# Stick-breaking attention: the next pair's projection products dealt out in half and whole slabs

**Trace summary.** One profiled execution on the slowest core, in us unless ns is written; L12 is line 12 of the kernel. 1 busy time (PEld: TensorE's weight loads), 2 busy tenths in 40 slices (PEclk: granted clock), 3 DMA queues, 4 the chain that ended last, 5 costly groups with the idle time before them and its releaser, 6 DMA issues.

```text
span 1848.7 us, 31672 instructions
## 1 busy us (share of the span) xinstructions
PE 1706.7 (92%) x11808; PEld 1472.0 (80%) x11808; DVE 990.1 (54%) x1544; ACT 486.7 (26%) x979; POOL 866.4 (47%) x802
## 2 busy tenths in 40 slices
PE   6899997978999999897889999997997999999996
PEld 2587865856888887896888777774897999999995
DVE  3677315245726665776773776676404555554003
ACT  2201012021026662213223554454312111110001
POOL 0345420435574507483541333331363677777771
PEclk9899999988999999898996999996897999999997
DMA  7364410104220002131111111110121233333331
GB/s 265 100 204 138 151 57 0 46 23 136 69 80 2 1 24 80 48 89 46 36 34 34 40 41 46 45 46 23 37 89 57 68 91 91 88 87 90 88 94 54
DMA packets 208382, 131.33 MB, mean 71 GB/s; under 512 B 5246, under 2 KB 194206, under 8 KB 208174
## 3 DMA queue, kind: packets, MB, share of 16 engines
q1 hardware_dynamic: 208302, 130.21, 23.3%
HBM read 128.10 MB, written 2.10 MB: 70 GB/s over the span
## 4 chain that ended last, share of the span: by engine, by line
PE 81%; DVE 13%; ACT 3%; issue 2%; DMA 1%; SPq 0%; DVEq 0%; POOL 0%; ACTq 0%; POOLq 0%; PEldq 0%
PE ps L1849 20%; PE ps L1850 19%; PE ps L1852 19%; PE ps L2097 2%; PE ps L2368 2%; PE ps L2126 2%; PE ps L2309 2%; DVE sq L1119 1%; PE ps L1900 1%; PE ps L2019 1%; PE ps L2084 1%; PE ps L2345 1%; DVE hp L1151 1%; DVE seg L1600 1%; PE ps L1834 1%
## 5 line engine op out<-in xcount | busy, mean ns | idle before, releaser
L650 POOL TENSOR_SCALAR w_hi<-raw 128x512 fp32r<-128x512 f32 x370 | 297.4, 804 | 867.7 <-PE ps L1852 438.0
L652 POOL TENSOR_TENSOR w_lo<-raw,w_hi 128x512 fp32r<-128x512 f32 x370 | 523.5, 1415 | 30.8
L1849 PE MATMUL ps<-op_hi,w_hi 128*128 128x512 f32 x704 | 256.5, 364 | 19.8 <-DVE op_lo L1162 13.0
L1849 PE MATMUL ps<-xn_hi,w_hi 128*128 128x264 f32 x848 | 242.5, 305 | 12.4 <-ACT zs L969 3.1
L1850 PE MATMUL ps<-op_lo,w_hi 128*128 128x512 f32 x704 | 243.3, 362 | 0.0
L1850 PE MATMUL ps<-xn_lo,w_hi 128*128 128x264 f32 x848 | 228.6, 290 | 0.0
L1852 PE MATMUL ps<-op_hi,w_lo 128*128 128x512 f32 x704 | 211.0, 359 | 0.0
L1849 PEld LDWEIGHTS ps<-xn_hi,w_hi 128*128 128x128 f32 x848 | 163.7, 193 | 47.2 <-issue 38.1
L1849 PE MATMUL ps<-u_hi,w_hi 128*128 128x264 f32 x704 | 189.5, 289 | 8.5 <-DVE u_lo L1744 6.6
L1850 PE MATMUL ps<-u_lo,w_hi 128*128 128x264 f32 x704 | 188.7, 288 | 0.0
L1849 PEld LDWEIGHTS ps<-op_hi,w_hi 128*128 128x128 f32 x704 | 135.0, 192 | 61.6 <-DVE op_lo L1162 11.8
(11 more groups left out here) (339 smaller groups left out, 3065.6 us busy)
## 6 DMA issues: line engine op xcount, KB each, us to landing
raw<-in_w_in SPq DMA_DIRECT2D x45, 512.0 KB, 3.8
raw<-in_w_up SPq DMA_DIRECT2D x44, 512.0 KB, 3.8
ada_ring<-in_ada_w SPq DMA_DIRECT2D x16, 1024.0 KB, 6.2
raw<-in_w_in_ab SPq DMA_DIRECT2D x20, 512.0 KB, 3.9
raw<-in_w_in_c SPq DMA_DIRECT2D x20, 512.0 KB, 3.8
ada_first<-in_ada_w SPq DMA_DIRECT2D x4, 2048.0 KB, 17.4
raw<-in_w_out SPq DMA_DIRECT2D x16, 512.0 KB, 4.0
raw<-in_w_down SPq DMA_DIRECT2D x16, 512.0 KB, 4.0
```

The costliest lines, as they stand in the source:

```text
L650: steps(nc.gpsimd.tensor_scalar(hi, r, 1.0, 0.0, ALU.mult, ALU.add))
L652: nc.gpsimd.tensor_tensor(lo, r, hi.bitcast(F32), ALU.subtract)\
L1849: mm(o[:, 512 * b:512 * b + n], w_h[:, k, :], hi[:, k0 + k, c0:c0 + n], start=a, stop=False)
```

**Timings so far.**

| what | value |
|---|---|
| median of 3 runs | 1849.43 us (1846.41 to 1852.5) |
| profiled execution's own time | 1850.53 us |
| its span in the profile | 1848.7 us |
| TensorE matmul busy | 1706.7 us (92%) |
| TensorE weight load busy | 1472.0 us (80%) |
| VectorE busy | 990.1 us (54%) |
| ScalarE busy | 486.7 us (26%) |
| GpSimd busy | 866.4 us (47%) |
| share of TensorE in the chain that ended last | 81% |

**Reference program.**

```python
proj = xn @ w_in[l]                      # q, k, v are column ranges of it
...
def block(args):
    i, qi = args
    q_pos = i * Q_BLOCK + jnp.arange(Q_BLOCK)
    valid = (key_pos[None, :] < q_pos[:, None]) & (key_pos[None, :] >= pad)
    zlog = jnp.einsum('bqhd,bkhd->bhqk', qi, kp) * scale
    log_beta = jax.nn.log_sigmoid(zlog)
    log_keep = jnp.where(valid, log_beta - zlog, 0.0)
    after = lax.cumsum(log_keep, axis=3, reverse=True) - log_keep
    w = jnp.where(valid, jnp.exp(log_beta + after), 0.0)
    return jnp.einsum('bhqk,bkhd->bqhd', w, vp)
```

**Change tried.** The table of eighths per step is replaced. The total for an iteration stays 48, that is six slabs. Where before every step but two (1 and 10) held two, three or four eighths, the new table gives four eighths to steps 0, 8, 9 and 17 and eight to steps 3, 6, 12 and 15; the other ten steps hold none. The order within a step, `SB_TAKE`, the loads of the weights and every other engine's program are unchanged.

```diff
-        SB_CHUNKS = {0: 4, 2: 3, 3: 3, 4: 2, 5: 3, 6: 3, 7: 2, 8: 4, 9: 4,
-                     11: 3, 12: 3, 13: 2, 14: 3, 15: 3, 16: 2, 17: 4}
+        SB_CHUNKS = {0: 4, 3: 8, 6: 8, 8: 4, 9: 4, 12: 8, 15: 8, 17: 4}
```

**Predicted.** TensorE was taken to bound the head-pair loop; 5.5 us of new waits less 1.4 us saved made about 4 us a pair, over seven pairs 28 us, giving 1877 us, 8 times in 10 between 1857 and 1902.

**After the run.** The edit cost 3.8% of the run time.

The changed kernel took 1919.62 us (1917.79 to 1920.54, 4 runs) against 1850.26 us (1846.41 to 1852.5, 4 runs): a ratio of 1.0376, 95% interval 1.0356 to 1.0396, so 69 us slower. The time lies above the range that was given.

The account below looks back on a forecast made before the run.

Parts of the forecast that it names:

- TensorE is the limit: Loop over the eight head pairs: TensorE busy 35.57 of 36.5 us for one pair, VectorE 25.93, ScalarE 18.18.
- the new waits: Steps 1, 2, 4, 5 and 7 of a pair, left without products: TensorE waits 5.5 us more a pair.
- The lead that a whole slab gives: Empty steps pass without waits after each whole slab: 10 us less, 1840 us; faster by over 0.3% had chance 0.11.
- The saving: TensorE in each pair: eight fewer runs of products, 0.17 us each, 1.4 us less time.
- a further risk: TensorE's clock without products, seen falling to mean 0.64 within five microseconds in the last pair; upward risk, no size given.

**Why the direction was right and the size was not.**

The change packed the next pair's 24 eighths of products, which had stood in eight of the nine steps of a pair, into four steps, and the kernel went from 1850.3 to 1919.6 us. The main cause, in two parts of like size: in the steps left without products TensorE waits for VectorE and ScalarE (5.45 us a pair instead of 0.77), and in and behind these waits its clock falls to 1.2 GHz, at which much of the next slab then runs (mean granted clock over seven pairs 0.82 instead of 0.98). Over these pairs TensorE was idle 35 us longer, and busy 33 us longer with the same matmuls: together the 68 us that the loop lost.

- **TensorE is the limit, and product-free steps make it wait.** The prediction said so, and it held. It put the new waits at 5.5 us a pair; measured over six pairs they grew by 4.7 us. Over the seven pairs that carry products this is 33 us. That the size came out so near is in part luck: it was scaled up from 3.1 us in the last pair, which has no whole slabs, and about half of what was measured stands in one step, the second behind a slab.
- **The lead that a whole slab gives.** The prediction named as the strongest way to a time not slower that a slab would let the other engines run far enough ahead. It does so for one step, the one right behind the slab, which shows no wait. For the step after that it does not: VectorE stood idle for 4.05 us in one such slab, because the scores that it needs are issued behind the slab, and then worked without a break while TensorE waited 2.81 us.
- **The saving.** The prediction counted eight runs of products fewer in a pair at 0.17 us each, 1.4 us. With every slab dealt out in two halves, four runs fewer, a pair without its waits was 0.25 us shorter, so 0.06 us a run and, as an estimate, 0.5 us for eight. The changed table itself, with idle matmuls in its waits and the clock at 1.00, took 40.5 us in a middle pair (1164.0 to 1204.5 us), of which 5.7 us were waits and idle matmuls: 34.8 us, about 0.7 us less than before. The 0.17 us was the whole difference between an eighth alone and one in a row. A possible reason, seen in one place: where the products are gone, fp32 work stands behind other fp32 work and starts later than a product would (0.96 us from the scores to the transposes at 1111.16, against 0.86 to a product at 1126.27 in the kernel before).
- **The step that failed: the sum had no term for the clock.** The prediction saw the clock fall to a mean of 0.64 in the last pair, called it a further risk, and gave it no price. With matmuls that compute nothing of use put into the waits, and the waits at least as long as before, the granted clock was 1.00 in most middle pairs and the time was 1888.3 us: 31 us lower. In three of the seven pairs these matmuls held the real work up by 1.5 to 2.7 us, some 6 us in all, so the clock cost about 37 us. Without them it fell to 0.50 during the 2.81 us wait, and an eighth then took 1.32 us instead of 0.73 until the clock came back at about 1125 us, 7.5 us after the first product. The Trainium skill, page "TensorE: Matmul & The Clock Gate", section "HAM oscillation — how this bites in real kernels", tells of a kernel whose repeated waits throw its matmuls back to half rate time after time; the trace agrees, at 0.50.
- **One place does more than half of it.** With two eighths moved from the slab of step 6 to step 5, where the 2.81 us wait stands, the kernel took 1882.8 us, 37 us less than the 1919.6 us; with every slab in two halves, and no two empty steps behind each other, it took 1854.6 us, a ratio of 1.0026 (1.0013 to 1.0038) to the kernel before.

Waits (33 us) and clock (about 37 us) less the saving (0.5 to 0.7 us in each of seven pairs, 3 to 5 us) make 65 to 67 of the 69 us. The prediction's own sum had 5.5 x 7 = 38 us of waits, nothing for the clock, and 10 us of saving.

**What to carry to other kernels.**

In this kernel filler work for the limiting engine was worth most where the other engines' chain is long; dealt out evenly it covers the waits, and packed together it leaves gaps that its own fixed order can't close. When a change leaves TensorE waiting, price two things: the wait, and the work behind the wait at the lower clock, which here cost as much again. A clock that falls in a stretch of the trace that already looks like the planned one is a term of the sum, not a remark on risk.

**What the runs showed of the hardware.**

The clock fell during a wait of 2.81 us, and one pair later also at about 1159 us, during scores that stood behind a wait of 1.23 us and ahead of one of 1.18 us. At 1196 to 1198 us it fell (mean 0.65) while TensorE was busy for the whole 2.00 us, with a wait of 0.91 us ending at 1194.1 us: the idle time just before a fall does not tell by itself whether it comes. It came back about 7.5 us after the first product behind the 2.81 us wait, in a stretch of an eighth, scores and further eighths without a wait. In the last pair of the kernel before, products behind outputs at a granted clock of 0.50 started at 1299.3 us and ran at 1.00 from 1301 us on: the way back was much shorter there. No run separates what makes the difference.

The scan of 272 columns in step 5 took 1.58 us, over twice the 0.72 us of an equal scan at 1106.9 us, and ended 0.6 us after GpSimd's subtraction of two tiles (1113.85 to 1115.44). The row of this scan before the change shows the same, 1.60 us at 1129.6 us, and there it cost nothing; here it lay inside the 2.81 us wait. The Trainium skill, page "SBUF — State Buffer", section "SBUF: two separate sides", says that a VectorE instruction with two SBUF inputs and a GpSimd one that reads SBUF share a port pair that only one of them holds at a time; the times here agree with that, but no run took the GpSimd work away.
